# Moving where the matmul operands begin in SBUF: a float32 three-block transformer on one core

## The chip, the core and the metric

The kernel runs on one core of a Trainium2 chip. The metric is the device time of one launch in microseconds (us). The kernel before takes 2551.73 us, the median of three runs (2548.78 to 2563.75). The engines are named as in the profile: PE is TensorE's matmul stream, PEld its weight loads, DVE is VectorE, ACT ScalarE, POOL GpSimd, and SP the queue that issues the DMAs.

## The reference

Three blocks run one after the other on x of 512 tokens by 1024 features, all in float32. Layer 0 mixes with stick-breaking attention, layer 1 with differential attention, and each is followed by a gated feed-forward part (1024 to 2816 to 1024). The third block has one wide projection (pooling, forgetting attention, a state-space mixer and three gates), merges the three branches, and ends in a convolved feed-forward part and a norm.

```
h   = rms_norm(x, g)
x   = x + mixer(h @ w_in) @ w_out
x   = x + (silu(h2 @ w_gate) * (h2 @ w_up)) @ w_down        # layers 0 and 1
...
merged = g0 * (y_pool @ p_pool) + g1 * (y_attn @ p_attn) + g2 * (y_ssd @ p_ssd)
x   = x + merged @ w_out;   x = x + conv_ffn(rms_norm(x, g))
```

Nearly all arithmetic is in these projections: an activation of 512 tokens times a weight matrix.

## The kernel before, in words

Activations lie with features on the 128 partitions and the 512 tokens along the free dimension. A projection is cut into units. One unit is one column tile of a weight matrix: 8 pieces of 128 x 128 (4 or 6 in a few units), 361 units in all. SP loads a unit into `raw`; ACT copies it into `w_hi` in the matmul's rounded type (line 530); POOL writes what the rounding left out, raw minus w_hi, into `w_lo` (line 511). The activations are split in the same way into a `_hi` and a `_lo` part. `product` (line 1460) then makes each unit from three runs of matmuls, hi times w_hi, lo times w_hi, hi times w_lo, all added up in one PSUM bank. Every matmul is 128 x 128 weights against 128 x 512 moving elements, and every one has a weight load of its own.

`raw`, `w_hi` and `w_lo` have two buffers each ("slots" 0 and 1); unit u uses slot u mod 2. The moving operands are of two families. The normed activations `h_hi` and `h_lo` are fixed buffers, used for all projections that read a norm's output. The others (`o` for the mixers' outputs, `gu` for the gated products, `yp`, `ya`, `ys` for the three branches, `m` for the merged value) lie in the arena, one region whose plans for the stages overlay each other.

`fixed` (line 180) lays the fixed buffers one behind the other, each rounded up to 32 bytes; the arena begins behind the last of them. Within every buffer of this chapter the pieces used by successive matmuls lie whole multiples of 512 bytes apart: 512 for the weights, 2048 for the moving operands. So the distance between the begin of a weight piece and the begin of a moving piece, taken modulo 512, is the same for all matmuls of a pair of buffers.

The order of instructions on each engine is written out by hand and held by semaphores; no scheduler decides it. PE's other work are the attention scores and weighted sums, transposes and sums of squares; some of it is plain float32, some in the rounded type with tables (`exact`) as weights, as in lines 1492 to 1496 (moving `soft_hi`, `soft_lo` in the arena) and 1709 (moving `c_minus`).

Of the kernel before, what the change touches and what calls it, by code (L numbers as in the profile page):

```python
# [17 lines left out]
P = 128  # L18
SEQ = 512
DM = 1024  # L20
KT = DM // P
# [131 lines left out]
def three_blocks(nc, tables, x, positions, attn_norm, w_in, w_out, q_norm, k_norm, lambda_q1, lambda_k1,  # L153
# [4 lines left out]
    f32, f32r, i32 = mybir.dt.float32, mybir.dt.float32r, mybir.dt.int32  # L158
# [14 lines left out]
    with ctx:  # L173
# [3 lines left out]

        top = [nc.sbuf_base + 31 & ~31]

        def fixed(name, shape, dt=f32):  # L180
            t = nc.alloc_sbuf_tensor_at(name, shape, dt, offset=top[0])
            top[0] += 4 * int(np.prod(shape[1:])) + 31 & ~31
            return t

        xT = fixed("xT", [P, KT, SEQ])
        h_hi = fixed("h_hi", [P, KT, SEQ], f32r)
        h_lo = fixed("h_lo", [P, KT, SEQ], f32r)
        raw = [fixed(f"raw{s}", [P, KT, P]) for s in range(2)]
        w_hi = [fixed(f"w_hi{s}", [P, KT, P], f32r) for s in range(2)]
        w_lo = [fixed(f"w_lo{s}", [P, KT, P], f32r) for s in range(2)]  # L190
        tab = fixed("tab", [P, T_EXACT])
        exact = fixed("exact", [P, len(EXACT) * P], f32r)
        vec = fixed("vec", [P, R_ALL + 1])
# [1764 lines left out]
```

## Time and profile before

| what | value |
|---|---|
| median of the runs | 2551.73 us (2548.78, 2551.73, 2563.75) |
| span of the profiled execution | 2560.2 us |
| mean granted TensorE clock | 0.970 of full speed |
| PE busy | 2438.4 us, 95% of the span |
| DVE, ACT, POOL busy | 1286.1, 769.7, 916.8 us |
| DMA | 188.36 MB, 74 GB/s |

The page gives the profiled execution its span, from the first to the last instruction, and no second time beside it; the span is 8.5 us above the median and inside the spread of the three runs. PE records overlap each other, since matmuls are pipelined: a record of 389 ns doesn't mean that the next matmul begins 389 ns later. How fast the matmuls follow each other is read from the starts of the rows.

### The profile page before, as it was taken

To read this page: it belongs to the slowest core of one execution; us is meant where nothing else is said; L and a number is where in the kernel's file an instruction comes from. 1 tells how busy PE (TensorE), PEld (TensorE's weight loads), DVE (VectorE), ACT (ScalarE), POOL (GpSimd) and SP (SyncE) were. 2 spreads that over 40 slices of the span, in tenths; PEclk is the share of its full clock that TensorE was granted. 3 is DMA by queue.
4 is the path that set the end of the run, shared out by engine and by line. 5 is a ranking of instruction groups with operands and counts; after the bars stand their busy time and mean duration, and the time that the engine had idled before them with its cause. 6 is when DMAs were issued, how large, how long until landed. Compare 5 with 4: busy or idle time off the path is not lost.

```text
span 2560.2 us, 30271 instructions
## 1 busy us (share of the span) xinstructions
PE 2438.4 (95%) x10380; PEld 1875.0 (73%) x10380; DVE 1286.1 (50%) x1903; ACT 769.7 (30%) x1165; POOL 916.8 (36%) x365
## 2 busy tenths in 40 slices
PE   8898999999999999999999999999989999999998
PEld 5666667888886666678888876668868877777786
DVE  4444435444313777654443145466553335888912
ACT  4333333222222343332222222224532223222222
POOL 2111114444453212144444542122235544444443
PEclk9888889999999999999999998999989999999999
DMA  4101102333332111123333331112223333222332
GB/s 124 41 25 41 33 25 82 99 98 92 91 99 72 42 49 47 35 79 94 98 98 93 90 82 51 48 43 66 54 55 101 91 95 91 82 82 82 88 98 85
DMA packets 368642, 188.36 MB, mean 74 GB/s; under 512 B 8968, under 2 KB 368185, under 8 KB 368569
## 3 DMA queue, kind: packets, MB, share of 16 engines
q1 hardware_dynamic: 368569, 187.36, 25.6%
q8 instruction: 49, 0.80, 0.1%
q14 instruction: 24, 0.20, 0.0%
HBM read 185.24 MB, written 2.10 MB: 73 GB/s over the span
## 4 chain that ended last, share of the span: by engine, by line
PE 80%; DVE 15%; issue 3%; ACT 1%; DVEq 1%; SPq 1%; DMA 0%; ACTq 0%
PE lin L1460 62%; DVE cout L1328 4%; DVE gu L1332 2%; PE S L1482 2%; PE S L1560 2%; PE ob L1507 1%; DVE cpad L1322 1%; PE S L1492 1%; PE S L1496 1%; PE S L1706 1%; DVE cout L1325 1%; DVE soft_hi L882 1%; PE ob L1727 1%; PE S L1484 1%; PE ob L1590 1%
## 5 line engine op out<-in xcount | busy, mean ns | idle before, releaser
L511 POOL TENSOR_TENSOR w_lo<-raw,w_hi 128x1024 fp32r<-128x1024 f32 x361 | 916.6, 2541 | 1622.0 <-ACT w_hi L530 1621.8
L530 ACT ACTIVATE w_hi<-raw 128x1024 fp32r<-128x1024 f32 x361 | 380.7, 1055 | 849.9 <-PE lin L1460 844.9
L1460 PE MATMUL lin<-h_hi,w_hi 128*128 128x512 f32 x1928 | 510.6, 408 | 33.4 <-DVE cpad L1322 25.8
L1460 PE MATMUL lin<-h_lo,w_hi 128*128 128x512 f32 x1928 | 485.6, 394 | 0.0
L1460 PE MATMUL lin<-h_hi,w_lo 128*128 128x512 f32 x1928 | 481.2, 392 | 0.0
L1460 PEld LDWEIGHTS lin<-h_hi,w_hi 128*128 128x128 f32 x1928 | 369.6, 194 | 129.8 <-DVE cpad L1322 30.8
L1460 PEld LDWEIGHTS lin<-h_lo,w_hi 128*128 128x128 f32 x1928 | 366.4, 191 | 78.4 <-issue 1.0
L1460 PEld LDWEIGHTS lin<-h_hi,w_lo 128*128 128x128 f32 x1928 | 362.8, 189 | 75.6 <-issue 0.5
L840 DVE TENSOR_TENSOR xt<-lin,xT 128x512 f32<-128x512 f32 x48 | 33.2, 691 | 333.3 <-PE lin L1460 333.3
L1460 PE MATMUL lin<-gu_hi,w_hi 128*128 128x512 f32 x528 | 135.0, 395 | 0.4 <-DVE cpad L1322 0.4
L1460 PE MATMUL lin<-gu_hi,w_lo 128*128 128x512 f32 x528 | 134.9, 395 | 0.0
L1460 PE MATMUL lin<-gu_lo,w_hi 128*128 128x512 f32 x528 | 134.9, 395 | 0.0
L1033 DVE TENSOR_TENSOR up<-lin,rsB 128x512 f32<-128x512 f32 x44 | 30.4, 692 | 205.9 <-PE lin L1460 205.9
L1460 PEld LDWEIGHTS lin<-gu_hi,w_hi 128*128 128x128 f32 x528 | 99.0, 188 | 24.7 <-DVE gu_lo L1336 0.8
L1460 PEld LDWEIGHTS lin<-gu_hi,w_lo 128*128 128x128 f32 x528 | 99.1, 188 | 24.1
L1460 PEld LDWEIGHTS lin<-gu_lo,w_hi 128*128 128x128 f32 x528 | 99.1, 188 | 24.1
L1328 DVE SCALAR_TENSOR_TENSOR cout<-cpad,vec,cout 128x512 f32<-128x512 f32 x88 | 108.5, 1233 | 12.0 <-DVE cout L1328 1.5
L1038 DVE TENSOR_SCALAR gu_hi<-gu 128x512 f32 (+1 forms) x44 | 105.3, 2393 | 6.4 <-DVE gu L1036 5.2
L535 ACT ACTIVATE sq<-xt 128x512 f32<-128x512 f32 x48 | 30.4, 633 | 199.7 <-DVE xt L840 199.7
L766 ACT ACTIVATE gate_s<-cout 128x512 f32<-128x512 f32 x22 | 13.9, 633 | 173.0 <-DVE cout L1328 173.0
L865 DVE SCALAR_TENSOR_TENSOR kb<-lin,rsB 128x512 f32<-128x512 f32 x8 | 5.5, 692 | 104.1 <-PE lin L1460 104.1
L1560 PE MATMUL S<-kb,qb 64*128 64x128 f32 (+3 forms) x128 | 53.7, 501 | 4.3 <-DVE kb L969 4.3
(305 smaller groups left out, 2765.4 us busy)
## 6 DMA issues: line engine op xcount, KB each, us to landing
raw<-in_w_in_dram SPq DMA_DIRECT2D x108, 512.0 KB, 3.7
raw<-in_w_gate_dram SPq DMA_DIRECT2D x44, 512.0 KB, 3.8
raw<-in_w_up_dram SPq DMA_DIRECT2D x44, 512.0 KB, 3.8
raw<-in_ffn_up_dram SPq DMA_DIRECT2D x44, 512.0 KB, 3.8
raw<-in_w_down_dram SPq DMA_DIRECT2D x32, 512.0 KB, 3.8
raw<-in_w_out_dram SPq DMA_DIRECT2D x24, 512.0 KB, 3.9
raw<-in_ffn_down_dram SPq DMA_DIRECT2D x16, 512.0 KB, 4.0
raw<-in_w_down_dram SPq DMA_DIRECT2D x16, 384.0 KB, 3.3
```

Source lines behind the costliest of these rows:

```text
L511: pool.tensor_tensor(w_lo[u.slot][:, :, :], raw[u.slot][:, :, :], w_hi[u.slot][:, :, :].bitcast(f32), ALU.subtract).then_inc(lo_ready, 1)
L530: act.activation(w_hi[u.slot][:, :, :], raw[u.slot][:, :, :], ACT.Copy).then_inc(hi_ready, 1)
L535: act.activation(sq[:, :], xt[r.slot][:, :], ACT.Square).then_inc(sq_ready, 1)
L840: dve.tensor_tensor(xt[r.slot][:, :], lin[v.slot][:, :], x_f, ALU.add).then_inc(evac, 1)
L882: s.did(dve.tensor_scalar(soft_hi[:, blk], soft[:, blk], 1.0, None, ALU.mult))
L1033: dve.tensor_tensor(up[:, :], lin[(v + 1).slot][:, :], rsB[:, :], ALU.mult).then_inc(evac, 1)
L1038: s.did(dve.tensor_scalar(gu_hi[:, f.ds(), :], gu[:, :], 1.0, None, ALU.mult))
L1328: s.did(dve.scalar_tensor_tensor(cout[j][:, :], cpad[j][:, k:k + SEQ], col[k], cout[j][:, :], ALU.mult, ALU.add))
L1332: s.did(dve.tensor_tensor(gu[:, :], gate_s[:, :], cout[1][:, :], ALU.mult))
L1460: ins = pe.matmul(acc, (wh, wh, wl)[part][:, k, :], (hi, lo, hi)[part][:, k0 + k, :], start=first and part == 0 and k == 0, stop=last and ...
L1482: pe.matmul(S[j][:, 0:SPAN[j]], kb[n.slot][rows_, P * j:P * j + P], qb[n.slot][rows_, P * j:SEQ], start=True, stop=True)
L1560: pe.matmul(dst[:, 0:N], qb[n.slot][rows_, P * i:P * i + P], kb[n.slot][rows_, 0:N], start=True, stop=True)
```

## The change

Buffers are laid out with extra bytes ahead of some of them: 64 ahead of `h_lo`, 0 and 192 ahead of the two `w_hi`, 64 and 160 ahead of the two `w_lo`. All that stands behind moves along; the arena begins 480 bytes later. No instruction is added, removed or moved, and no shape, type or stride is another.

```diff
-        def fixed(name, shape, dt=f32):
+        def fixed(name, shape, dt=f32, ahead=0):
+            top[0] += ahead
             t = nc.alloc_sbuf_tensor_at(name, shape, dt, offset=top[0])
...
-        h_lo = fixed("h_lo", [P, KT, SEQ], f32r)
+        h_lo = fixed("h_lo", [P, KT, SEQ], f32r, ahead=64)
...
-        w_hi = [fixed(f"w_hi{s}", [P, KT, P], f32r) for s in range(2)]
-        w_lo = [fixed(f"w_lo{s}", [P, KT, P], f32r) for s in range(2)]
+        w_hi = [fixed(f"w_hi{s}", [P, KT, P], f32r, ahead=(0, 192)[s]) for s in range(2)]
+        w_lo = [fixed(f"w_lo{s}", [P, KT, P], f32r, ahead=(64, 160)[s]) for s in range(2)]
```

Worked out from the sizes in the code, the begin of each buffer modulo 512, counted from that of `h_hi`:

| buffer | before | after |
|---|---|---|
| h_hi | 0 | 0 |
| h_lo | 0 | 64 |
| raw0, raw1 | 0, 0 | 64, 64 |
| w_hi0, w_hi1 | 0, 0 | 64, 256 |
| w_lo0, w_lo1 | 0, 0 | 320, 480 |
| exact (tables as weights) | 288 | 256 |
| arena (o, gu, yp, ya, ys, m, soft, c_minus) | 128 | 96 |

And the distance of each pair of `product`, weights minus moving operand, modulo 512:

| pair | before | after, slot 0 | after, slot 1 |
|---|---|---|---|
| h_hi with w_hi | 0 | 64 | 256 |
| h_lo with w_hi | 0 | 0 | 192 |
| h_hi with w_lo | 0 | 320 | 480 |
| arena's hi and lo with w_hi | 384 | 480 | 160 |
| arena's hi with w_lo | 384 | 224 | 384 |

For lines 1492, 1496 and 1711, exact minus arena, the distance is 160 before and after.

## Rows read from the trace of the kernel before

**Rows 1.** The page: span, busy time, chain that ended last, by engine.
```profile
span 2560.2 us, 30271 instructions
PE 2438.4 (95%) x10380; PEld 1875.0 (73%) x10380; DVE 1286.1 (50%) x1903; ACT 769.7 (30%) x1165; POOL 916.8 (36%) x365
PE 80%; DVE 15%; issue 3%; ACT 1%; DVEq 1%; SPq 1%; DMA 0%; ACTq 0%
```

**Rows 2.** Line 1460's instructions: duration ns min/median/max, first and last start.
```profile
L1460 PEld LDWEIGHTS lin<-h_hi,w_hi x1928: 186/188/338, 23.6 to 2417.1; 128*128 128x128 f32 x193
L1460 PE MATMUL lin<-h_hi,w_hi x1928: 387/389/1415, 23.6 to 2417.4; 128*128 128x512 f32 x193
...
L1460 PE MATMUL lin<-gu_hi,w_lo x528: 392/395/398, 670.5 to 2544.8; 128*128 128x512 f32 x176
```

**Rows 3.** Timeline of PE, gate and up of layer 0: start us, us, what, count.
```profile
472.78 1.98 PE L1460 MATMUL lin<-h_lo,w_hi 128*128 128x512 f32 x8
474.59 1.98 PE L1460 MATMUL lin<-h_hi,w_lo 128*128 128x512 f32 x8
...
481.85 1.98 PE L1460 MATMUL lin<-h_hi,w_hi 128*128 128x512 f32 x8
```

**Rows 4.** Timeline of PE, two stretches with the moving operand in the arena.
```profile
402.95 2.02 PE L1460 MATMUL lin<-o_hi,w_hi 128*128 128x512 f32 x8
...
410.39 1.79 PE L1460 MATMUL lin<-o_lo,w_hi 128*128 128x512 f32 x7
...
682.20 2.03 PE L1460 MATMUL lin<-gu_hi,w_hi 128*128 128x512 f32 x8
...
687.80 2.03 PE L1460 MATMUL lin<-gu_hi,w_hi 128*128 128x512 f32 x8
```

**Rows 5.** Timeline of PE, stick-breaking exponents: tables as weights, two heads.
```profile
303.20 0.52 PE L1496 MATMUL S<-soft_hi,exact 128*128 128x384 f32 x1
303.52 0.52 PE L1496 MATMUL S<-soft_lo,exact 128*128 128x384 f32 x1
303.84 0.41 PE L1496 MATMUL S<-soft_hi,exact 128*128 128x256 f32 x1
364.19 0.40 PE L1492 MATMUL S<-soft_hi,exact 128*128 128x512 f32 x1
364.65 0.34 PE L1496 MATMUL S<-soft_hi,exact 128*128 128x384 f32 x1
365.00 0.28 PE L1496 MATMUL S<-soft_hi,exact 128*128 128x256 f32 x1
381.27 0.39 PE L1492 MATMUL S<-soft_hi,exact 128*128 128x512 f32 x1
381.74 0.34 PE L1496 MATMUL S<-soft_hi,exact 128*128 128x384 f32 x1
```

**Rows 6.** Stretches of rows 5, 3, 4: busy us by engine, granted clock, DMA share, GB/s.
```profile
303.20:304.26 1.06, 1.06 (x5) 1.06 (x4) 0.00 (x0) 0.00 (x0) 0.00 (x0) 0.50 0.51 146
364.19:365.24 1.05, 1.05 (x8) 0.96 (x6) 0.00 (x0) 0.00 (x0) 0.00 (x0) 1.00 0.00 0
472.78:481.85 9.07, 9.07 (x42) 7.51 (x40) 3.77 (x3) 1.58 (x2) 4.54 (x2) 1.00 0.22 63
682.20:687.80 5.60, 5.60 (x26) 4.50 (x24) 2.87 (x5) 1.58 (x2) 2.91 (x1) 1.00 0.25 73
```

**Rows 7.** Longest pieces of the chain that ended last: start us, us, what.
```profile
92.52 9.81 PE lin L1460 x32
105.06 1.89 PE lin L1460 x8
113.21 1.91 PE lin L1460 x8
...
433.00 357.18 PE lin L1460 x1560
...
1898.33 200.92 PE lin L1460 x864
...
2206.29 2.69 DVE gu L1332
...
2218.79 2.69 DVE gu L1332
...
2421.78 123.45 PE lin L1460 x528
```

**Rows 8.** Timeline, gate and up of the third block: PE's wait, DVE's writes into cpad.
```profile
2211.06 2.14 PE L1460 MATMUL lin<-h_hi,w_hi 128*128 128x512 f32 x8 [1.24 <-DVE cpad L1322]
2210.32 0.68 DVE L1322 TENSOR_TENSOR cpad<-lin,rsB 128x512 f32<-128x512 f32 x1
2213.54 0.68 DVE L1322 TENSOR_TENSOR cpad<-lin,rsB 128x512 f32<-128x512 f32 x1
```

## The prediction, made before the run

> **What bounds the kernel now.** I read the page first. PE is busy 95% of the span and makes 80% of the chain that ended last, DVE 15% [rows 1]. Then the chain's longest pieces: whole stretches of it are `product`'s matmuls and nothing else, 1560 of them in 357.18 us, 864 in 200.92, 528 in 123.45 [rows 7]. There the time is the number of matmuls times the step from one start to the next. A step that the addresses make longer or shorter goes straight into the time.
>
> So the step is what I measured, from the starts of rows rather than from durations. With h as moving operand, 40 matmuls take 481.85 - 472.78 = 9.07 us: 226.7 ns a step [rows 3]. With gu, 24 take 5.60 us, 233.3 ns; with o, 32 take 7.44 us, 232.5 ns [rows 4]. The clock is fully granted in these stretches [rows 6], 2.4 GHz, so 512 columns by themselves are 213.3 ns. A step thus loses 13.4 ns with h and 19.2 to 20.0 ns in the arena. That this is the steady step everywhere is checked by the chain: gate and up of layer 0 are 1056 matmuls with h, and 504 of the 1560 are with gu; 1056 x 226.7 + 504 x 233.3 = 357.0 us, against 357.18 [rows 7].
>
> Is it the address that makes the difference of 6 ns between the families? Shape, type, weight buffers and PSUM banks are the same, and the weight load takes 188 ns in the middle [rows 2]. What differs is the address of the moving operand: distance 0 for h, 384 for the arena. A third distance stands in the trace, 160, where tables are the weights of the stick-breaking exponents: two matmuls of 512 columns take 0.46 us in one place and 0.47 in another, 232.5 ns a step [rows 5]. So of three distances, one costs 226.7 and two cost 232 to 233.
>
> One more row says what kind of loss it is. Where the clock was granted at half, 1.2 GHz [rows 6], after PE had waited, matmuls of 384 columns at distance 160 follow each other in 0.32 us [rows 5]: 384 / 1.2 is 320 ns, and nothing is lost. At full clock two such matmuls take 0.35 us, 175 each against 160, so 15 ns are lost. The loss belongs to a moving operand that is read at full speed while the next weights are loaded beside it.
>
> **The change part by part.** No instruction is added, removed or moved on any engine or queue; the waits are the same. There are three kinds of edits.
>
> *Pairs with h.* Line 1460 has 3 x 1928 = 5784 matmuls with h [rows 2]. Units take the slots in turn, so each of the six pairs has a sixth of them. One pair (h_lo with w_hi0) keeps distance 0, five get 64, 320, 256, 192 and 480, none of which the trace shows. Bounds for a new distance: below, 213.3 ns, where nothing is lost; above, as far over the arena's step as that is over h's, 233 + 6.5 = 239.5. I take 233, since both of the other distances that rows show lie there, and h's own 0 is the exception. That is 233 - 226.7 = 6.3 ns a matmul.
>
> How many of them are on the path? In the third block's gate and up (1056 matmuls with h) the chain runs through DVE: its products come 2218.79 - 2206.29 = 12.50 us apart [rows 7], while 48 steps of 226.7 are 10.88 us, and PE waits 1.24 us in a round [rows 8]. Steps of up to 250 ns or so are hidden there; I count nothing. Gate and up of layers 0 and 1, 2112 matmuls, are wholly on the path, as are the merge's 576 gate matmuls [rows 7]. The remaining 2040 are in the mixers, where they alternate with attention work. In a stick-breaking pair 32 + 8 + 8 of its 72 stand in the chain [rows 7], the others beside DVE; in the other mixers nearly all do. I count three quarters, 1530. Sum: 2112 + 576 + 1530 = 4218, of which five sixths, 3515, have a new distance. 3515 x 6.3 ns = 22 us more.
>
> *Pairs in the arena.* The arena has 3 x 528 matmuls with gu [rows 2], 384 with o, 192 with ys, 192 with m and 192 with yp and ya: 2544, nearly all in the long pieces. About a sixth, gu_hi and its like with the w_lo of slot 1, keep 384; some 2120 are new. 160 is one of the new ones and is priced by rows 5 at 232.5, which is the step they have. For 480 and 224 the same bounds hold; taken at 233 they cost nothing. 0 us.
>
> *Everything else that moves.* raw's 64 bytes shift the target of the loads, and tables, vectors and the arena shift what DVE, ACT and POOL touch. The distances of the tables to the arena stay (160). DVE writes cpad0 and cpad1, which begin 2080 bytes apart and so 32 bytes apart modulo 64, in 0.68 us each [rows 8]; a shift by 32 costs that engine nothing that the trace can show. 0 us; if that cover were wrong, the 12.5 us round would show it first.
>
> **Sum:** +22 us. The counts come from one execution of 2560.2 us, which is 8.5 us over the median; I add the sum to the median: 2551.7 + 22 = 2574 us, 0.9% more.
>
> **The rivals.**
>
> *A distance can be free, and several are (faster).* At half clock nothing was lost at 160, so the loss isn't built into the pair of instructions; it could vanish at a good distance also at full clock. If half of the new pairs stepped in 213.3 and the other half in 233: with h -13.4 x 1758 + 6.3 x 1758 = -12 us, in the arena -20 x 1060 = -21 us, together -33: 2518 us. All of them free: -47 - 42 = -89, 2463 us. For it: three distances are few. Against it: none of the three comes nearer to 213.3 than 13 ns, although 0 and 384 are far apart. It decides from a fifth of the pairs on: there the 22 us are paid back (a share p of free pairs brings (13.4 + 6.3) x 3515 p + 20 x 2120 p ns, 112 us times p), and from 0.43 on the gain passes 1%.
>
> *The new distances are worse than 233 (slower).* Single matmuls with gu range from 392 to 398 ns where h has 389 in the middle [rows 2], so a step isn't the same from one matmul to the next, and a distance could hold it at its long end or beyond. At 239.5: 12.8 x 3515 + 6.3 x 2120 = 45 + 13 = 58 us: 2610 us.
>
> *The address does nothing.* The families differ in more than their distance: h's runs come between other stages' runs, and each run begins with its own history. Then all steps stay: 2552 us. The Trainium skill speaks for this rival ("SBUF — State Buffer", section "Who interferes with whom"): PE has two read ports, one for the moving operand and one for the weights, independent, and PE never waits on anyone. By it no distance could cost anything and the sum would be 0. The trace agrees only in part: at 1.2 GHz the two reads cost nothing, at 2.4 GHz 13 to 20 ns a step are lost [rows 3 to 6], which the rule leaves without a cause.
>
> The same source has a price for a step in which nothing is lost ("TensorE: Matmul & The Clock Gate", section "Wait — 56ns, not 53.3ns?"): 215.7 ns for 512 columns, against my 213.3; by it the fully free case would gain some 14 us less (2.4 ns times 5635). No row here shows it.
>
> **How the numbers follow.** This kernel's runs differ by 0.6%, and 1%, 25.5 us, is about what can be told from no change. The main case (new distances near 233) has a chance of 0.47; with the count on the path and 232.5 to 235 its own range is 2563 to 2586, so 0.28 goes to within 1% and 0.19 to slower. The address does nothing: 0.12, all within. Free distances, a fifth or more of the pairs: 0.24, of which 0.19 is faster by over 1% and 0.05 within. Worse than 233: 0.17, all slower. Together: faster 0.19, within 1% 0.45, slower 0.36. The range runs from the half-free case, 2520, to 2600, short of the worst case: about 0.1 is left out at either end.
>
> **What would show it.** In gate and up of layer 0, runs of eight matmuls with h must now differ by pair: h_lo with slot 0 still 1.81 us from start to start, the five others 1.86. If they are all 1.81, the address does nothing. If some are 1.71 to 1.73, the free rival holds for that distance. With gu, the runs at 384 (gu_hi with slot 1's w_lo) must stay at 1.87. DVE's round of 12.5 us in the third block must not move. The forecast is wrong above all if 0 isn't the good exception but one of many good distances, or if one distance is far dearer than any seen.

## The result, and the profile after

The changed kernel takes 2576.43 us, the median of four runs (2569.68, 2573.13, 2579.72, 2583.54), against 2550.26 us of four runs before. The ratio is 1.0101, 95% interval 1.0066 to 1.0136: the change costs about 1%, 17 to 35 us. The forecast was 2574.

In the changed file every line behind line 180 has a number higher by one: `product`'s matmul is line 1461, the cast of the tables 1352. First the page of the profiled execution, its span, busy times and chain, as in [rows 1].

```profile
span 2581.5 us, 30271 instructions
PE 2460.6 (95%) x10380; PEld 1872.1 (73%) x10380; DVE 1286.1 (50%) x1903; ACT 768.9 (30%) x1165; POOL 916.0 (35%) x365
PE 79%; DVE 16%; issue 3%; ACT 1%; DVEq 1%; SPq 1%; DMA 0%; ACTq 0%
```

The same instructions on the same engines; DVE, ACT and POOL are as busy as before to within 1 us, and only PE has become busier, by 22.2 us. Next the chain that ended last, to be laid beside [rows 7] (start us, us, what).

```profile
23.14 2.86 DVE exact L1352
26.04 19.47 PE lin L1461 x72
...
435.45 362.52 PE lin L1461 x1560
...
1149.78 362.50 PE lin L1461 x1560
...
1917.94 203.21 PE lin L1461 x864
...
2226.85 2.71 DVE gu L1333
...
2239.37 2.69 DVE gu L1333
...
2442.48 123.38 PE lin L1461 x528
```

The 1560 matmuls that took 357.18 us take 362.52: 232.4 ns each in place of 229.0. The 864 take 2.3 us more. The 528 with gu alone are unchanged (123.45 and 123.38), and DVE's round in the third block is 2239.37 - 2226.85 = 12.52 us, where it was 12.50. At the top of the chain stands something that the change doesn't explain, the 2.86 us cast; I come to it under the last run.

How the pairs differ is seen in PE's timeline (start us, us, what, count), to be compared with [rows 3] and [rows 4]. The step is again worked out from the starts. The run at 479.84 and the two behind it are a unit of slot 1, the three from 485.41 a unit of slot 0.

```profile
479.84 2.01 PE L1461 MATMUL lin<-h_hi,w_hi 128*128 128x512 f32 x8
481.68 2.02 PE L1461 MATMUL lin<-h_lo,w_hi 128*128 128x512 f32 x8
483.54 2.03 PE L1461 MATMUL lin<-h_hi,w_lo 128*128 128x512 f32 x8
485.41 2.02 PE L1461 MATMUL lin<-h_hi,w_hi 128*128 128x512 f32 x8
487.27 2.00 PE L1461 MATMUL lin<-h_lo,w_hi 128*128 128x512 f32 x8
489.11 2.03 PE L1461 MATMUL lin<-h_hi,w_lo 128*128 128x512 f32 x8
...
690.08 2.02 PE L1461 MATMUL lin<-gu_hi,w_hi 128*128 128x512 f32 x8
...
695.66 2.03 PE L1461 MATMUL lin<-gu_hi,w_hi 128*128 128x512 f32 x8
...
701.26 1.56 PE L1461 MATMUL lin<-gu_hi,w_hi 128*128 128x512 f32 x6
...
2231.63 2.12 PE L1461 MATMUL lin<-h_hi,w_hi 128*128 128x512 f32 x8 [1.00 <-DVE cpad L1323]
```

With h, a run of eight took 1.81 us from start to start. Now the runs at distances 192, 480 and 64 take 1.86 to 1.87 (481.68, 483.54 and 485.41 to their next), and those at 256 and at 0 take 1.84 (479.84 and 487.27). With gu, units take 5.58 and 5.60 us, 232.5 and 233.3 ns a step, as before. In the third block PE now waits 1.00 us for DVE in a round, 1.24 before [rows 8]: the longer steps eat PE's own waiting.

The steps of each pair over all such runs of both layers (median, ns):

| pair | slot 0: distance, step | slot 1: distance, step |
|---|---|---|
| h_hi with w_hi | 64: 232.8 | 256: 230.6 |
| h_lo with w_hi | 0: 229.1 | 192: 232.2 |
| h_hi with w_lo | 320: 233.4 | 480: 233.5 |
| gu with w_hi | 480: 233.4 | 160: 233 |
| gu_hi with w_lo | 224: 233.5 | 384: 232.6 |

Before, the six pairs with h stood at 226.6 to 226.8 and those with gu at 233.2 to 233.4.

The program's stages, each from the start of its first matmul to that of the next stage's first, in us; all columns but the first are differences to before. The start counts from the begin of the span and includes the first 72 matmuls of `product`. The outputs of layers 0 and 1 begin with their last unbroken piece, and gate and up of these layers behind their first unit, which runs ahead of the norm. "Again" is the last run below, the same changed kernel once more. The last column is e2, also below, in which no distance is another than before: it shows what varies by itself. The expectations below count the stages from marks some 10 us earlier, so their figures differ by up to 2 us (5.2 and 5.3 for 5.4, and in e5's 11.4 for 10.4).

| stage | before | after | again | e2 |
|---|---|---|---|---|
| start | 41.0 | +5.3 | +0.8 | +0.1 |
| stick-breaking | 346.8 | -3.0 | -17.1 | -16.0 |
| its output | 44.6 | +0.2 | +1.7 | 0.0 |
| gate/up 0 | 234.4 | +5.4 | +5.4 | 0.0 |
| down 0 | 123.2 | -0.1 | -0.1 | 0.0 |
| mixer of layer 1 | 303.2 | +1.5 | +1.6 | -0.3 |
| its output | 46.5 | +0.2 | +0.1 | +0.1 |
| gate/up 1 | 234.4 | +5.4 | +5.4 | 0.0 |
| down 1 | 123.2 | -0.1 | -0.1 | 0.0 |
| mixers of block 3 | 401.0 | +4.9 | +4.9 | +3.2 |
| merge | 200.8 | +2.3 | +2.3 | 0.0 |
| its output | 48.8 | -1.4 | -1.4 | 0.0 |
| gate/up of block 3 | 273.9 | +0.2 | +0.2 | -0.1 |
| down of block 3 | 123.3 | -0.1 | -0.1 | -0.5 |
| end | 15.1 | +0.7 | +0.6 | +0.9 |

One stage is not the change's: stick-breaking moves by 14 us between two executions of one kernel, and in the fourteen profiles of this chapter it takes 329 to 347 us. A view of stretches (us, busy time and count of PE, PEld, DVE, ACT and POOL, granted clock, DMA share, GB/s) of 45 to 390 us, of before:

```profile
45.00:390.00 345.00, 313.08 (x1212) 220.09 (x1212) 138.90 (x238) 129.91 (x271) 50.53 (x21) 0.88 0.12 34
```

and of the changed kernel's last run:

```profile
45.00:390.00 345.00, 313.02 (x1268) 222.34 (x1268) 151.32 (x258) 135.69 (x280) 58.71 (x24) 0.92 0.13 37
```

In the same 345 us the second gets 1268 matmuls done and the first 1212: it comes further into the program, and its mean granted clock is 0.92, not 0.88. The 1.4 us that the output of block 3 is shorter are clock as well: in the 5.6 us behind PE's wait for m_hi it was 0.70 before and 1.00 in both executions of the changed kernel. So a step of some ns is read below from gate and up, down and merge, where two executions of the changed kernel agree to 0.1 us. In the mixers a difference of 3 us can be chance, in a down 0.5 (e2), and the whole time is used only where many runs stand behind it.

### The profile page after: what moved, and what is told of

It reads as the page before. It is cut to its first block, busy times and chain, and to the rows that moved or that the text cites. A ratio compares the mean times of both kernels' runs of the same rounds, so it can differ in the third digit from the quotient of the medians.

```text
span 2581.5 us, 30271 instructions
## 1 busy us (share of the span) xinstructions
PE 2460.6 (95%) x10380; PEld 1872.1 (73%) x10380; DVE 1286.1 (50%) x1903; ACT 768.9 (30%) x1165; POOL 916.0 (35%) x365
## 4 chain that ended last, share of the span: by engine, by line
PE 79%; DVE 16%; issue 3%; ACT 1%; DVEq 1%; SPq 1%; DMA 0%; ACTq 0%
PE lin L1461 62%; DVE cout L1329 4%; DVE gu L1333 2%; PE S L1483 2%; PE S L1561 2%; PE ob L1508 1%; DVE cpad L1323 1%; PE S L1493 1%; PE S L1497 1%; PE S L1707 1%; DVE cout L1326 1%; DVE soft_hi L883 1%; DVE soft_lo L885 1%; PE ob L1728 1%; PE ob L1591 1%
## 5 line engine op out<-in xcount | busy, mean ns | idle before, releaser
L1461 PE MATMUL lin<-h_hi,w_hi 128*128 128x512 f32 x1928 | 522.0, 414 | 31.2 <-DVE cpad L1323 21.4
L1461 PE MATMUL lin<-h_lo,w_hi 128*128 128x512 f32 x1928 | 492.9, 398 | 0.0
L1461 PE MATMUL lin<-h_hi,w_lo 128*128 128x512 f32 x1928 | 491.7, 396 | 0.0
```

The lines of the kernel that those rows point to most:

```text
L1461: ins = pe.matmul(acc, (wh, wh, wl)[part][:, k, :], (hi, lo, hi)[part][:, k0 + k, :], start=first and part == 0 and k == 0, stop=last and ...
```

## The experiments

The theory: the step of a matmul is set by the distance of its weights to its moving operand, and 0 is the good one. The rivals: the place of a buffer counts, not the distance; other distances are free; the arena's move, not that of the weights, brings the loss. A yardstick that fits one line for each kernel is the piece of 1560 matmuls (1032 with h, 528 with gu) that stands in every chain: its us, and that by 1560.

| kernel | distances with h | distances with gu | us | ns a matmul |
|---|---|---|---|---|
| before | 0 | 384 | 357.18 | 229.0 |
| after | 0, 64, 192, 256, 320, 480 | 160, 224, 384, 480 | 362.52 | 232.4 |
| e1 | 0 | 0 | 353.66 | 226.7 |
| e2 | 0 | 384 | 357.18 | 229.0 |
| e3 | 64, 192 | 448, 64 | 361.13 | 231.5 |
| e4 | 256, 448 | 128, 320 | 358.02 | 229.5 |
| e5 | 0 | 0 | 353.67 | 226.7 |
| e6 | 0 and 256 | 0 and 256 | 353.66 | 226.7 |
| e7 | 32, 96 | 32, 96 | 364.64 | 233.7 |
| e8 | +16, -16 | +16, -16 | 360.06 | 230.8 |
| e9, half the weight columns | 0 | 384 | 359.40 | 230.4 |
| e10 | 64, 256, 320, 480 | 448, 128, 192, 352 | 361.27 | 231.6 |
| e11 | 0 | 416 | 357.20 | 229.0 |
| e12 | as after | as after | 362.50 | 232.4 |

### e1: the arena alone to distance 0

```diff
-        arena0 = top[0]
+        arena0 = top[0] + 384
```

> The kernel before, with the arena alone moved by 384 bytes, so that every pair of the projection has distance 0. Distance theory (0 modulo 512 is the one good distance): the step with gu falls from 233.3 to 226.7 ns, 2544 matmuls x 6.6 ns = 17 us less, about 2533 us, ratio 0.993. Rival, the family theory (runs from the arena are slower for another reason than their address): gu stays at 233.3 and the time at 2550. Rival, the place theory (where each operand begins, not the distance, decides): the arena now begins where h does modulo 512, so it also says 226.7; this run doesn't tell it from the distance theory.

The chain of e1:

```profile
424.87 353.66 PE lin L1461 x1560
...
2404.72 119.98 PE lin L1461 x528
```

and its timeline of PE in down of layer 0:

```profile
688.60 1.98 PE L1461 MATMUL lin<-gu_hi,w_hi 128*128 128x512 f32 x8
...
694.04 1.30 PE L1461 MATMUL lin<-gu_hi,w_hi 128*128 128x512 f32 x5
```

24 steps with gu take 5.44 us, 226.7 ns: h's step to the tenth. So the 6 ns between the two families come from where the arena begins; whether through the distance or the place, e2 tells. Each down loses 3.5 us (123.45 to 119.98 in the chain), the merge 2.9. Outside stick-breaking the profile is 10.4 us shorter than before's. The time says less: 2544.21 us in 12 runs beside 2544.02 in 23 of before, ratio 0.9985 (0.9959 to 1.001). The mean granted clock of these runs has a median of 0.971, that of before's 0.976, and in before's 23 runs 0.001 of mean clock goes with some 2.15 us (a line through them). At 0.971 that line gives 2555.7 us for before. At the same clock e1 is thus 11 us shorter, but its runs got less clock. That is hardly chance: in e5 and e6, which also have good distances alone, the medians are 0.971 and 0.9725 beside before's 0.975, and in e2, where no distance is another, it is before's 0.976. How the distances come to change the granted clock isn't shown.

### e2: everything moved together

```diff
-        xT = fixed("xT", [P, KT, SEQ])
+        xT = fixed("xT", [P, KT, SEQ], ahead=96)
```

> The kernel before, with every buffer moved by the same 96 bytes: all distances stay as before (0 with h, 384 in the arena), every begin modulo 512 is another. Distance theory: steps 226.7 with h and 233.3 with gu, time unchanged at 2550 us. Place theory: h loses its good place, steps near 233 with h, 4218 matmuls on the path x 6.3 ns = 27 us more, about 2577.

```profile
417.16 357.18 PE lin L1461 x1560
```

The chain's piece is before's to the hundredth, and the ratio 1.0004 (0.9977 to 1.0032; 2548.13 us). All places are others by 96 bytes, no distance is, and the steps stay: the rival of the place falls, and e1's gain is the distance's.

### e3 and e4: two distances each, one for each slot

In both, w_hi and w_lo of a slot stand at the same distance, so that a unit keeps one distance throughout.

```diff
-        w_hi = [fixed(f"w_hi{s}", [P, KT, P], f32r) for s in range(2)]
-        w_lo = [fixed(f"w_lo{s}", [P, KT, P], f32r) for s in range(2)]
+        w_hi, w_lo = [], []
+        for s in range(2): w_hi.append(fixed(f"w_hi{s}", [P, KT, P], f32r, ahead=(64, 128)[s])); w_lo.append(fixed(f"w_lo{s}", [P, KT, P], f32r, ahead=(0, 0)[s]))
```

That is e3, weights at 64 and 192; e4 has `(256, 192)`, which gives 256 and 448. The arena stays at 128 in both.

> Both moving operands h_hi and h_lo as before; the weights of slot 0 begin 64 bytes behind, those of slot 1 192 bytes behind, so that a unit's 24 matmuls all have one distance (64 or 192; in the arena 448 or 64). Distance theory: all steps with h near 233, about 27 us more than before. Rival, the mixing theory (a run settles at the low step at any distance, if the distance doesn't change every eight matmuls as in the changed kernel): steps fall towards 227 within a unit, in the arena too, and the time is 2540 to 2555 us.

> As the run before, with the weights of slot 0 at 256 and of slot 1 at 448 bytes behind h (in the arena 128 and 320). Distance theory: near 233 at all four, about 27 us more; if the period is 256 and not 512, slot 0 with h has 226.7 and only half of it is lost. Mixing theory: towards 227 within a unit.

The timeline of e3, from a unit of slot 0 (64) to one of slot 1 (192) and on:

```profile
458.98 2.03 PE L1461 MATMUL lin<-h_hi,w_hi 128*128 128x512 f32 x8
...
464.58 1.99 PE L1461 MATMUL lin<-h_hi,w_hi 128*128 128x512 f32 x8
...
470.08 2.03 PE L1461 MATMUL lin<-h_hi,w_hi 128*128 128x512 f32 x8
```

At 64 a unit takes 5.60 us, 233.3 ns a step; at 192 5.50, 229.2. The timeline of e4, slot 0 (256) and slot 1 (448):

```profile
457.37 1.98 PE L1461 MATMUL lin<-h_hi,w_hi 128*128 128x512 f32 x8
...
462.81 2.00 PE L1461 MATMUL lin<-h_hi,w_hi 128*128 128x512 f32 x8
...
468.30 1.98 PE L1461 MATMUL lin<-h_hi,w_hi 128*128 128x512 f32 x8
```

256 gives 5.44 us, 226.7 ns, as good as 0. 448 gives 5.49, 228.8, like 192 in e3. So what counts is the distance modulo 256, not 512, and 192 (64 short of the next multiple) lies between the good and the bad. By the theory as it stood, with 0 alone good, all four were to step near 233; e4's expectation had the period of 256 as the other case. A distance held for a whole unit doesn't settle at 227 either: 64 stays at 233.3. With gu, e3's 448 steps in 231.1 to 232.2 ns (medians), not in 229, so the value at 64 short isn't one number. One run each took 2567.71 and 2565.80 us. e4's time must not be read as its steps': outside stick-breaking its stages sum to some 6 us more than before's.

### e5: everything at 0, the tables too

The arena as in e1, and `exact` at the arena's distance (`ahead=224` for `exact`, `arena0 = top[0] + 160`), so that the tables of the stick-breaking exponents stand at 0 as well.

> The arena at distance 0 as in e1, and the tables (exact) at distance 0 from the arena too. Distance theory: gate, up and down steps 226.7 ns everywhere, and the stick-breaking exponents' matmuls of 512 columns at 227 instead of 232.5; against the kernel before about 12 us less in the stages outside stick-breaking (e1 had 11.4 us less there) and 1 to 3 us less inside: ratio 0.994 to 0.996. Rival: the gain is given back elsewhere, as e1's ratio of 0.9985 could mean: ratio 0.998 to 1.000 again.

2540.27 us in 12 runs, 2548.24 in 23 of before, ratio 0.9967 (0.9942 to 0.9993). The step is 226.7 everywhere in `product`. The tables gain as well, as PE's timeline shows:

```profile
54.67 0.39 PE L1493 MATMUL S<-soft_hi,exact 128*128 128x512 f32 x1
54.90 0.39 PE L1493 MATMUL S<-soft_lo,exact 128*128 128x512 f32 x1
55.12 0.33 PE L1497 MATMUL S<-soft_hi,exact 128*128 128x384 f32 x1
```

This pair of exponent matmuls of 512 columns takes 0.45 us, where before had 0.46 and 0.47 [rows 5]. In the trace's records at full clock the step from soft_hi to soft_lo is 226 or 227 ns in seven of eight pairs, where before it is 236 or 237 in seven of nine. So the distance acts on other weights and another moving operand too. What that is worth in time can't be read, since it lies in the stage that varies.

### e6: the changed kernel's mixture, with 0 and 256 alone

```diff
-        h_lo = fixed("h_lo", [P, KT, SEQ], f32r)
+        h_lo = fixed("h_lo", [P, KT, SEQ], f32r, ahead=256)
...
+        w_hi = [fixed(f"w_hi{s}", [P, KT, P], f32r, ahead=(0, 256)[s]) for s in range(2)]
...
-        arena0 = top[0]
+        arena0 = top[0] + 128
```

> h_lo, the two w_hi and the arena lie so that the pairs' distances are 0 or 256 and change from run to run of eight matmuls. If the period is 256 bytes, both are the good distance, no run has to settle anew: all steps 226.7 with h and with gu, time as e1. If the period is 512 and 256 is only good when held for a whole unit (e4 had 226.6 at 256 with h): steps of 229 to 233 in the pairs at 256. Mixing as such (a change of address from run to run costs, whatever the distance): 229 to 233 in all pairs.

The distance changes from run to run as in the changed kernel, but only between 0 and 256. The timeline:

```profile
452.97 1.98 PE L1461 MATMUL lin<-h_hi,w_hi 128*128 128x512 f32 x8
...
474.73 1.98 PE L1461 MATMUL lin<-h_hi,w_hi 128*128 128x512 f32 x8
```

96 steps take 21.76 us, 226.7 ns. Going from one of these to the other costs nothing. 2538.86 us in 10 runs, ratio to before 0.9959 (0.9932 to 0.9985), which can't be told from e5's.

### e7 and e8: smaller distances

e7 sets the weights 32 and 96 behind a multiple of 512 (`ahead=(32, 64)`, `arena0 = top[0] + 288`), for h and the arena alike. e8 goes below the 32 bytes to which buffers are rounded, with views into larger buffers, 16 bytes behind a multiple (slot 0) and 16 short of one (slot 1):

```diff
-        w_hi = [fixed(f"w_hi{s}", [P, KT, P], f32r) for s in range(2)]
-        w_lo = [fixed(f"w_lo{s}", [P, KT, P], f32r) for s in range(2)]
+        both = [fixed(f"w{s}", [P, 2 * KT * P + 64], f32r)[:, by:by + 2 * KT * P].rearrange("p (t k n) -> p t k n", t=2, k=KT) for s, by in enumerate((4, 60))]
+        w_hi, w_lo = [[w[:, t, :, :] for w in both] for t in range(2)]
-        arena0 = top[0]
+        arena0 = top[0] + 128
```

> Weights of slot 0 at 32, of slot 1 at 96 behind h, the arena and h at the same place, so both families show both distances. Seen so far: 0 and 256 step in 226.7, 192 and 448 in 229, all others (64, 128, 160, 224, 320, 384, 480) in 232 to 233.5. Expected for 32 and 96: 232 to 233.5, with h as with gu. Rival: a free distance (213 to 220) is hidden among the two that are left.

> Finer than a buffer can be laid: the weights of slot 0 begin 16 bytes behind a multiple of 256 from h, those of slot 1 16 bytes ahead of one (views into larger buffers); the arena is at 0 modulo 256. If the good distance is a narrow one, both step in 229 to 233.5. If it is as wide as 32 bytes, 226.7. A free distance (213 to 220) would show here last.

e7 has the longest piece of 1560 of all, 364.64 us, with 233.3 to 234.4 ns a step in every pair; 2579.15 us in one run. In e8 w_hi and w_lo have one name; its timeline:

```profile
459.91 1.99 PE L1461 MATMUL lin<-h_lo,w 128*128 128x512 f32 x8
461.74 3.86 PE L1461 MATMUL lin<-h_hi,w 128*128 128x512 f32 x16
465.44 2.03 PE L1461 MATMUL lin<-h_lo,w 128*128 128x512 f32 x8
467.30 3.85 PE L1461 MATMUL lin<-h_hi,w 128*128 128x512 f32 x16
```

The run with the slot at -16 takes 1.83 us (228.8 ns), the one at +16 takes 1.86 (232.5). 16 bytes beyond the multiple already cost nearly all there is to lose, 16 short of it a third; so a distance doesn't get worse gradually. 2561.41 us in one run.

### e9: half of the weight columns

Only the first 64 of the 128 weight columns are loaded and used in `product`, so that half of every projection's output is left out; DVE clears the PSUM banks once at the start.

```diff
-                        ins = pe.matmul(acc, (wh, wh, wl)[part][:, k, :], (hi, lo, hi)[part][:, k0 + k, :],
+                        ins = pe.matmul(acc[0:64, :], (wh, wh, wl)[part][:, k, 0:64], (hi, lo, hi)[part][:, k0 + k, :],
```

> The kernel before; in the projections' matmuls only the first 64 of 128 weight columns are loaded and used, so half of every projection's output is left out (zero), and the time is read for the step alone. Addresses as before. If the 13 ns that a step loses at distance 0 are made by reading the weights beside the moving operand, about half of it goes: 220 ns with h, 223 ns with gu. If it is a fixed cost of a weight load or of a matmul at full clock: 226.7 and 233.3 as before.

A weight load, from the view of line 1461, and three runs, from the timeline:

```profile
L1461 PEld LDWEIGHTS lin<-h_hi,w_hi x1928: 132/134/230, 23.5 to 2406.2; 128*64 128x64 f32 x193
```

```profile
456.06 2.00 PE L1461 MATMUL lin<-h_hi,w_hi 128*64 128x512 f32 x8
457.90 1.99 PE L1461 MATMUL lin<-h_lo,w_hi 128*64 128x512 f32 x8
...
461.58 2.00 PE L1461 MATMUL lin<-h_hi,w_hi 128*64 128x512 f32 x8
```

The load fell from 188 to 134 ns, yet a unit takes 5.52 us, 230 ns a step: the loss of h at distance 0 rose from 13.4 to 16.7 ns, that of gu fell only from 20.0 to 17.7 (231 ns). Both theories missed. The loss isn't so much for each weight column, nor is it fixed; the good state at 0 seems to need more than the begin of the buffers. What the two reads do to each other stays open. 2549.17 us in one run.

### e10 and e11: the change in halves

e10 moves the weights as the change does and leaves h_lo and the arena where they were; e11 moves the arena alone, by the change's 480.

```diff
+        w_hi = [fixed(f"w_hi{s}", [P, KT, P], f32r, ahead=(64, 192)[s]) for s in range(2)]
+        w_lo = [fixed(f"w_lo{s}", [P, KT, P], f32r, ahead=(64, 160)[s]) for s in range(2)]
+        arena0 = top[0] + 32
```

> Of the change only the four weight buffers' moves (64, 256, 320, 480 from h); h_lo and the arena stay where they were. With the period of 256 that e6 showed: slot 0 with h at 64, 64, 64 steps in 232.5 to 233.5; slot 1 at 256, 256 settles to 226.7 within its 16 matmuls and pays 233 at 480. Gate and up of a layer (233.9 us from 433 on before) 4.0 to 5.0 us longer, against 5.3 for the whole change. If 256 is no good distance after a run at another: 6 to 7 us longer.

> Of the change only the arena's move by 480 bytes; with the weights at their old place its distance is 416 instead of 384. 416 is 160 modulo 256: gu's step stays at 233 to 234, down's part (122.9 us before) within 0.5 us, h at 226.7. If the arena's begin at an odd multiple of 32 costs the other engines something, the stages with DVE on the path (third block's gate and up, 268.2 us) get longer by more than 1 us.

The timeline of e10, a unit of slot 1 in which the first two runs stand at 256, the third at 480:

```profile
456.73 2.00 PE L1461 MATMUL lin<-h_hi,w_hi 128*128 128x512 f32 x8
458.57 1.98 PE L1461 MATMUL lin<-h_lo,w_hi 128*128 128x512 f32 x8
460.39 2.03 PE L1461 MATMUL lin<-h_hi,w_lo 128*128 128x512 f32 x8
```

Behind a unit at 64 and 320 the first run at 256 takes 1.84 us and the second 1.82. Behind a bad distance the good one needs some matmuls until it has its effect. In the changed kernel good and bad distances alternate from run to run, so its two good pairs never get all of it: in the runs at 0 behind 64 the single steps are 226, 236, 228, 233, 231, 227, 227, 227 ns (medians).

e10's gate and up are 5.2 us longer in each layer, a little over the 4 to 5 expected; the change's are 5.4 longer. Its one run took 2569.32 us. e11's chain piece:

```profile
433.90 357.20 PE lin L1461 x1560
```

Gate, up, down and DVE's stage of the third block are before's to 0.0 us; its one run took 2563.63 us, with a span of 2561.6, before's profiled span plus 1.4. So the weights' move brings nearly the whole loss, and beside the old weights the arena's costs nothing. Beside the new ones it does cost: in e10 slot 0 meets gu at 448 and 192, steps in 228.9 to 230.0 ns (medians), and each down is 1.1 us shorter than before. The change's arena puts these pairs at 480 and 224 and takes that back, so the piece is 361.27 us in e10 and 362.52 in the changed kernel. h_lo's move was not tried alone.

### e12: the changed kernel once more

No edit against the changed kernel.

> The changed kernel once more, to see what in its profile is chance. From the steps: gate and up of each layer again 5.2 us longer than before. By chance: the first product waited 5 us longer in the first profile because DVE's cast of the tables began 0.04 us behind POOL's subtraction and took 2.85 instead of 0.69 us; in this profile the start takes 31 to 33 us as before if that was chance, 36 us again if the addresses cause it. Stick-breaking between 328 and 345 us, as in the other profiles.

2566.54 us, in a run with a mean clock of 0.976, at which before's line stands at 2545: 22 us more. What differed at the start is seen in the timelines. The changed kernel's first execution:

```profile
23.10 2.34 POOL L512 TENSOR_TENSOR w_lo<-raw,w_hi 128x1024 fp32r<-128x1024 f32 x1 [4.71 <-ACT w_hi L531]
23.14 2.85 DVE L1352 CAST exact<-exact_in 128x1024 fp32r<-128x1024 f32 x1 [0.23 <-DMA skip<-in_ssd_d_dram]
...
26.04 2.93 PE L1461 MATMUL lin<-h_hi,w_hi 128*128 128x512 f32 x6 [2.99 <-DVE exact L1352]
```

and its second:

```profile
23.35 0.69 DVE L1352 CAST exact<-exact_in 128x1024 fp32r<-128x1024 f32 x1
...
23.62 2.67 POOL L512 TENSOR_TENSOR w_lo<-raw,w_hi 128x1024 fp32r<-128x1024 f32 x1 [4.71 <-ACT w_hi L531]
...
24.09 2.13 PE L1461 MATMUL lin<-h_hi,w_hi 128*128 128x512 f32 x8 [0.52 <-DVE exact L1352]
```

Where DVE's cast of the tables begins ahead of POOL's subtraction it takes 0.69 us; where it begins 0.04 us behind, 2.85, until POOL is done. In all thirteen other profiles of this chapter it takes 0.68 or 0.69 us. PE waits for it, begins its first product 2 us later and runs its first 72 matmuls in 19.47 us (the chain shown first), e12 in 16.97. The cast waited for a load to land, the subtraction for ACT's w_hi. As far as these profiles show, 4.5 of the 21.3 us between before and after are thus chance, and stick-breaking's -3.0 hides another part of the sum. Outside both stages e12 is 20.6 us longer than before.

## Why the prediction was right

Forecast +22 us; the medians differ by 26 (17 to 35), the stages outside start and stick-breaking by 19.0 and 20.6 (the two executions), e12 from before's line at its clock by 22. The main case, new distances near 233 ns, is what happened. By its steps:

- *Gate and up of layers 0 and 1.* 2112 matmuls, five sixths at +6.3 ns, gives 11.1 us. The stages of the table hold 2064 of them, which makes 10.8, and measure 5.4 + 5.4 = 10.8 in both executions. Two errors cancel in this: the pairs that I priced at 233 are at 232.2 to 233.5, but 256 is at 230.6, and the pair at 0, which I left at 226.7, is at 229.1.
- *The merge.* 480 x 6.3 = 3.0 us forecast for its 576 gate matmuls. 504 of them stand in the chain's piece of 864, which makes 2.6 us there; the piece grew by 2.3.
- *The mixers.* 1275 x 6.3 = 8.0 us forecast, stick-breaking's part included. Measured outside it, in the mixer of layer 1, the mixers of block 3 and the outputs of both layers: 6.7 us, and 8.4 in e12. But e2, with no new distance, is 3.2 us longer in the mixers of block 3, and e6, with good distances alone, 5.8 in the mixer of layer 1. So this term is borne out only to some us, and stick-breaking's own part can't be read.
- *The third block's gate and up,* forecast at nothing: PE's wait shrank from 1.24 to 1.00 us [rows 8] and DVE's round is 12.52 us. The cover held.
- *The arena,* forecast at nothing: down -0.1 us in each layer, 0.0 in e11. Here the change couldn't help or harm since 384 is as bad as 160, 224 or 480; the runs still at 384, which were to stay at 1.87 us, step in 232.6 ns, 1.86.
- *Everything else,* nothing: DVE, ACT and POOL are busy as before.

What failed is a reason, not the sum. I took 0 modulo 512 to be the one good distance, and "h_lo with slot 0 still 1.81 us from start to start, the five others 1.86" was to be the sign of it. The runs are 1.84 at 0, 1.84 at 256, 1.86 to 1.87 at the rest. The good distances are the multiples of 256 (e4, e6), and a run that comes from a bad distance settles only after several matmuls (e10). So the pair that I thought safe lost 2.4 ns, a new pair lost 2.4 ns less than forecast, and the two cancelled: there the sum was lucky. Nor was the loss shown to come from the next weights being loaded beside the moving operand, as I read it at half clock: with loads of 134 in place of 188 ns the step at 0 became longer (e9).

One count was off without harm. The piece of 1560 is 1032 matmuls with h and 528 with gu, since the first 24 of gate and up run ahead of it; 1032 x 226.7 + 528 x 233.3 = 357.1 us, again the measured piece.

The rivals: "the address does nothing" falls with e1 and e2. The Trainium skill, "SBUF — State Buffer", section "Who interferes with whom", has PE read the moving operand and the weights through two independent ports and wait for nobody. These runs differ from it: identical instructions step in 226.7 to 234 ns at full clock by their distance alone (e1, e6, e7), and the measurement decides. "Free distances" falls as far as it was tried: none of the distances 0, 16, 32, 64, 96, 128, 160, 192, 224, 240 modulo 256 gives less than 226.7 ns, so that against 213.3 at least 13.4 ns of a step stay lost everywhere. "Worse than 233" holds in e7 only, and by 1 ns.

## What to carry to other kernels

Where PE's stream sets the time, work out the begin of the weights minus the begin of the moving operand for each pair that follows each other, and read the step from the starts of runs, not from durations. In this kernel multiples of 256 bytes are some 6 ns of 233 better than most others, and mixing good distances with bad ones spoils the good ones; putting all pairs at 0 or 256 (e6) gave 0.4% for the price of some padding. Compare such small steps by stage, with the start and any stage whose granted clock varies left out, since two executions of one kernel differed by 14 us in one stage.

## What the runs showed of the hardware that was not expected

- The period is 256 bytes, and it is not symmetric: 16 bytes beyond a multiple costs 232.5 ns a step, 16 short of it 228.8, 64 short 228.8 to 229.2 with h and up to 232.2 with gu, 64 beyond 233.3 (e3, e4, e8).
- The effect of a good distance has a memory: 1.84 us for the first run of eight behind a bad distance, 1.82 for the second (e10), 226.7 ns a step when it is held (e6); from 0 to 256 and back nothing is lost (e6).
- Loads of 64 weight columns are shorter (134 ns in place of 188), and the step at distance 0 longer (230 in place of 226.7 ns, e9). Not explained.
- A cast on DVE of 0.69 us took 2.85 where POOL's subtraction began 0.04 us earlier, in one profile of fourteen. The Trainium skill, "SBUF — State Buffer", section "Who interferes with whom", says that only the port pair which DVE shares with GpSimd causes contention, as an exclusive lock. The trace fits that: the cast ends at 25.99, 0.55 us behind the end of POOL's row, and no run was made to test it.
